# Input projection and attention of a layer: the order of four projection units, of the gate chain and of three weight splits is changed

### What does this kernel compute?

```python
u = rms_norm_2(h, norm1_gain[l])
proj = u @ w_in[l]
gq, gk, gv, gg, zf, zb, aq, ak, av = jnp.split(proj, split_points, axis=-1)
o_gla = gla_group(gq, gk, gv, gg, zf, zb, ...)
o_att = gqa_group(aq, ak, av, ...)
h = h + jnp.concatenate([o_gla, o_att], axis=-1) @ w_out[l]
h = h + hier_moe(rms_norm_2(h, norm2_gain[l]), ...)

# gla_group: both directions, chunks of 64 tokens
la = log_sigmoid(z @ up + bias) / GLA_GATE_NORM          # b: its running sum in a chunk
scores = where(mask, (qf * exp(b - b_ref)) @ (kf * exp(b_ref - b)).T, 0)
o = scores @ vf + (qf * exp(b)) @ states                 # states: decayed sums of (kf*exp(b_last-b)).T @ vf
return rms_norm_2(o_f + o_b, out_gain) * silu(g)

# gqa_group: 8 query heads, 2 key heads, width 64
qh, kh = rope(rms_norm_2(q)) * dh**-0.5, rope(rms_norm_2(k))
return rms_norm_2(softmax(qh @ kh.T) @ vh, out_gain)
```

### What does the change do?

Units 6 and 7 become gv and units 8 and 9 become gg, with PSUM banks 4 and 5 for gv and 6 and 7 for gg; the banks of the linear attention's scores, keys and states are exchanged to fit. TensorE's transposes of aq and ak come ahead of units 8 and 9 and not between them. On VectorE the low split of unit 7 and the read of gq and gk come ahead of the gate chain (L1385 to L1387) and the low split of unit 8 comes ahead of its second part (L1393); the low splits of units 10 and 11 move from inside the attention loop to ahead of it, and that of unit 12 from behind the loop to head 5. On ScalarE the splits and the Silu move in the same sense. The wait of the linear attention's norm for GpSimd's power moves to head 6 as a whole, through a helper that stood before:

The zero matmuls of heads 1 to 4 are left out. The diff without the exchanged bank numbers and the tables of semaphore counts:

```diff
@@ win_pe
         by_channel(pe, u + 5, 3, xT)
         pe.wait_ge(*mark("qk_read", 1))
-        halves(6, 6, 0)
-        halves(7, 6, 1)
-        halves(8, 4, 0)
+        halves(6, 4, 0)
+        halves(7, 4, 1)
         pe.wait_ge(s("qk"), 1)
         pe.wait_ge(*mark("gate_read", 1))
...
         last.then_inc(s("akT"), 1)
-        halves(9, 4, 1)
+        halves(8, 6, 0)
+        halves(9, 6, 1)
         gqa_pe(pe)
@@ gla_scores_pe, gla_keys_pe
-        pe.wait_ge(*mark("sg_read", 1))
+        pe.wait_ge(*mark("gv_read", 1))
...
-        pe.wait_ge(*mark("gv_read", 1))
+        pe.wait_ge(*mark("sg_read", 1))
@@ win_act
         act.activation(blk(3), blk(5), ACT.Ln, bias=1.0).then_inc(s("softplus"), 1)
         ahead_hi(act, u + 5)
-        ahead_hi(act, u + 6)
-        act.wait_ge(s("used"), u + 8)
-        for tt in range(TT):
-            last = act.activation(wk(SG + 512 * tt, 512), bank(6 + tt), ACT.Silu, scale=row_scale(tt))
-        last.then_inc(s("sg_read"), 1)
-        ahead_hi(act, u + 7)
         act.wait_ge(*mark("aqT", 1))
         act.activation(xw(QT, 1024), ps[:, 0:2, :].rearrange("p b n -> p (b n)"), ACT.Copy)
         act.wait_ge(*mark("akT", 1))
         act.activation(wk(KT, T), bank(2, T), ACT.Copy).then_inc(s("akt"), 1)
+        ahead_hi(act, u + 6)
         act.wait_ge(*mark("d1d3", 1))
...
-        act.wait_ge(s("used"), u + 10)
+        act.wait_ge(s("used"), u + 8)
         for tt in range(TT):
             last = act.activation(wk(GV + 512 * tt, 512), bank(4 + tt), ACT.Copy, scale=row_scale(tt))
         last.then_inc(s("gv_read"), 1)
+        ahead_hi(act, u + 7)
+        ahead_hi(act, u + 8)
+        act.wait_ge(s("used"), u + 10)
+        for tt in range(TT):
+            last = act.activation(wk(SG + 512 * tt, 512), bank(6 + tt), ACT.Silu, scale=row_scale(tt))
+        last.then_inc(s("sg_read"), 1)
         gqa_act(act)
@@ win_dve
         ahead_lo(dve, u + 3)
-        dve.wait_ge(*mark("gate_read", 1))
-        dve.tensor_scalar(blk(4), blk(2), 0.0, 1.0 / 16, ALU.min, ALU.mult)
-        dve_step(dve, dve.tensor_scalar(blk(3), blk(2), -1.0, None, ALU.mult))
-        dve.tensor_tensor(blk(3), blk(3), blk(2), ALU.max).then_inc(s("absx"), 1)
         ahead_lo(dve, u + 4)
         dve.wait_ge(s("used"), u + 6)
         dve.tensor_tensor(wk(GQ, 1024).rearrange("p (q t) -> p q t", q=4), ps[:, 2:4, :].rearrange("p b (q t) -> p (b q) t", q=2),
                           rb2(4), ALU.mult).then_inc(s("gqk_read"), 1)
+
+        dve.wait_ge(*mark("gate_read", 1))
+        dve.wait_ge(*mark("gqk_read", 1))
+        dve.tensor_scalar(blk(4), blk(2), 0.0, 1.0 / 16, ALU.min, ALU.mult)
+        dve_step(dve, dve.tensor_scalar(blk(3), blk(2), -1.0, None, ALU.mult))
+        dve.tensor_tensor(blk(3), blk(3), blk(2), ALU.max).then_inc(s("absx"), 1)
+        dve.tensor_scalar(wk(GQ, 512), wk(GQ, 512), DK ** -0.5, None, ALU.mult)
+        ahead_lo(dve, u + 5)
         dve.wait_ge(*mark("softplus", 1))
         dve_step(dve, dve.scalar_tensor_tensor(blk(2), blk(3), -1.0 / 16, blk(4), ALU.mult, ALU.add))
...
-        ahead_lo(dve, u + 5)
+        ahead_lo(dve, u + 6)
...
-        ahead_lo(dve, u + 6)
...
         last.then_inc(s("d1d3"), 1)
-        dve.wait_ge(*mark("gqk_read", 1))
-        dve_step(dve, dve.tensor_scalar(wk(GQ, 512), wk(GQ, 512), DK ** -0.5, None, ALU.mult))
...
         dve_step(dve, last)
+        ahead_lo(dve, u + 7)
+        ahead_lo(dve, u + 8)
         gqa_dve(dve)
@@ gqa_pe
-                keep_busy(pe, 4, P_BANK)
+                if t > 4:
+                    keep_busy(pe, 4, P_BANK)
@@ gqa_act
-                ahead_hi(act, U_WIN + 8)
@@ gqa_dve
-            if t == 1:
-                ahead_lo(dve, U_WIN + 7)
-            if t == 3:
-                ahead_lo(dve, U_WIN + 8)
...
             if t == 5:
                 weighted(0)
+                ahead_lo(dve, U_WIN + 9)
+            if t == 6:
                 dve.wait_ge(*mark("g_ssq", 1))
-                dve.tensor_scalar(small[:, 72:80], small[:, 64:72], 1.0 / DV, EPS, ALU.mult, ALU.add).then_inc(s("all_mean"), 1)
-            if t == 6:
-                dve.wait_ge(*mark("g_rstd", 1))
+                rstd_dve(dve, "g", [(64, 8, DV)], 72, 8)
...
         weighted(1)
-        ahead_lo(dve, U_WIN + 9)
@@ packed_weights
-    out["win_units"] = columns(w, [2080, 1568, 1824, 0, 256, 1024, 1280, 512, 768], 256)
+    out["win_units"] = columns(w, [2080, 1568, 1824, 0, 256] + [512 + 256 * q for q in range(4)], 256)
```

More of the change, by code:

```diff
@@ L151, in program @@
             ("win_pe", [("logits", 1), ("aqT", 1), ("akT", 1), ("gscores", 1), ("kl_T", 1), ("kv", 1), ("own", 1), ("past", 1)]),
-            ("win_dve", [("zt", 1), ("absx", 1), ("gqk_read", 1), ("d1d3", 1), ("qe_ke", 1), ("kl", 1), ("masked", 1), ("states", 1), ("osum", 1)]),
-            ("win_act", [("qk_read", 1), ("gate_read", 1), ("softplus", 1), ("sg_read", 1), ("e", 4), ("gv_read", 1), ("klt", 1), ("past_read", 1)])):
+            ("win_dve", [("zt", 1), ("gqk_read", 1), ("absx", 1), ("d1d3", 1), ("qe_ke", 1), ("kl", 1), ("masked", 1), ("states", 1), ("osum", 1)]),
+            ("win_act", [("qk_read", 1), ("gate_read", 1), ("softplus", 1), ("e", 4), ("gv_read", 1), ("sg_read", 1), ("klt", 1), ("past_read", 1)])):
         base = 0
@@ L1197, in gla_scores_pe @@
                         half = slice(64 * (n % 2), 64 * (n % 2) + 64)
-                        last = pe.matmul(ps[half, 6 + par, c:c + CH], work[rows, A[1] + at:A[1] + at + CH],
+                        last = pe.matmul(ps[half, 4 + par, c:c + CH], work[rows, A[1] + at:A[1] + at + CH],
                                          work[rows, A[0] + at:A[0] + at + CH], start=True, stop=True, skip_group_check=True)
@@ L1207, in gla_keys_pe @@
                 for r in range(2):
-                    last = pe.transpose(bank(4 + d, P, P * (2 * tt + r)), wk(A[8] + 512 * d + T * r + P * tt, P), ident)
+                    last = pe.transpose(bank(6 + d, P, P * (2 * tt + r)), wk(A[8] + 512 * d + T * r + P * tt, P), ident)
         last.then_inc(s("kl_T"), 1)
@@ L1219, in gla_kv_pe @@
                     for par in range(2):
-                        b = 6 - 2 * odd + d
+                        b = 4 + 2 * odd + d
                         c = ((n // 2) * 2 + r) * DV
@@ L1446, in gla_masked_dve @@
                     dst = work[rows, A[(3, 7)[d]]:A[(3, 7)[d]] + 1024].rearrange("p (g c) -> p g c", c=2 * P)[:, :, par * P + 64 * half:par * P + 64 * half + 64]
-                    src = ps[rows, 6 + par, 256 * d:256 * d + 256].rearrange("p (g c) -> p g c", c=64)
+                    src = ps[rows, 4 + par, 256 * d:256 * d + 256].rearrange("p (g c) -> p g c", c=64)
                     last = dve.copy_predicated(dst, mask, src)
@@ L1455, in added @@
         def added(d, n, r):
-            return bank(6 - 2 * (n % 2) + d, DV, ((n // 2) * 2 + r) * DV)
+            return bank(4 + 2 * (n % 2) + d, DV, ((n // 2) * 2 + r) * DV)
         for q in range(3):
@@ L1580, in gqa_act @@
                 act.wait_ge(*mark("kl_T", 1))
-                act.activation(blk(6), ps[:, 4:6, :].rearrange("p b n -> p (b n)"), ACT.Copy).then_inc(s("klt"), 1)
-                ahead_hi(act, U_WIN + 8)
+                act.activation(blk(6), ps[:, 6:8, :].rearrange("p b n -> p (b n)"), ACT.Copy).then_inc(s("klt"), 1)
             if t == 3:
```

### Where does the old version spend its time?

How to read it: one execution, slowest core, us unless ns; L and a number is a source line. 1 busy time by engine, 2 the same in 40 slices (tenths; PEclk the granted TensorE clock), 3 DMA queues, 4 the chain that set the end, 5 groups by cost and what they waited for, 6 DMA issues and landing times.

```text
span 1715.6 us, 25040 instructions
## 1 busy us (share of the span) xinstructions
PE 1598.4 (93%) x9419; PEld 1004.9 (59%) x9419; DVE 550.9 (32%) x880; ACT 473.3 (28%) x748; POOL 130.7 (8%) x216
## 2 busy tenths in 40 slices
PE   7999999999999999999999999899989999998984
PEld 7989998967999898864443443333333333333331
DVE  5665656674655578441101010101001010010112
ACT  4344343643443456421111111111111111111111
POOL 4000000002000033000000000000000000000010
PEclk9999999999999999999999999999999999999998
DMA  9545553523555542489999999999999999999994
GB/s 370 210 164 189 178 196 111 194 89 115 192 186 182 185 148 100 171 336 422 421 421 420 421 422 422 420 422 421 422 420 421 422 421 422 420 422 420 422 420 173
DMA packets 78237, 528.89 MB, mean 308 GB/s; under 512 B 10655, under 2 KB 10788, under 8 KB 16068
## 3 DMA queue, kind: packets, MB, share of 16 engines
q1 hardware_dynamic: 71856, 517.19, 75.2%
q0 software_dynamic: 6240, 10.37, 1.7%
q10 hardware_dynamic: 52, 0.02, 0.0%
HBM read 519.74 MB, written 7.80 MB: 307 GB/s over the span
## 4 chain that ended last, share of the span: by engine, by line
PE 56%; SPq 22%; DMA 12%; DVE 4%; issue 3%; ACT 2%; POOLq 0%; POOL 0%; DVEq 0%; ACTq 0%
SPq L1908 21%; PE ps L240 11%; PE ps L242 11%; PE ps L241 11%; PE ps L1946 10%; DMA ring<-in_moe_units 10%; PE ps L1955 5%; PE ps L1965 3%; DMA x_slots<-in_moe_units 2%; ACT w_hi L223 1%; PE ps L1973 1%; PE ps L247 1%; DVE w_lo L227 1%; DMA ring<-in_conv_units 0%; PE ps L408 0%
## 5 line engine op out<-in xcount | busy, mean ns | idle before, releaser
L1946 PE MATMUL ps<-ring,work 128*64 128x512 f32 x1208 | 291.9, 613 | 46.8 <-DMA ring<-in_moe_units 31.5
L227 DVE TENSOR_TENSOR w_lo<-ring,w_hi 128x2048 fp32r<-128x2048 f32 (+2 forms) x110 | 248.4, 2261 | 186.6 <-ACT w_hi L223 185.4
L2146 DVE TENSOR_TENSOR work<-ps,work 128x256 f32<-128x256 f32 x64 | 27.2, 425 | 806.8 <-ACT work L2076 806.8
L240 PE MATMUL ps<-xT_hi,w_hi 128*128 128x256 f32 x960 | 270.1, 281 | 3.0 <-DVE xT_lo L484 3.0
L242 PE MATMUL ps<-xT_hi,w_lo 128*128 128x256 f32 x960 | 268.6, 280 | 0.0
L241 PE MATMUL ps<-xT_lo,w_hi 128*128 128x256 f32 x960 | 268.6, 280 | 0.0
L223 ACT ACTIVATE w_hi<-ring 128x2048 fp32r<-128x2048 f32 (+2 forms) x110 | 205.7, 1872 | 192.2 <-PE ps L242 189.3
L1946 PEld LDWEIGHTS ps<-ring,work 128*64 128x64 f32 x1208 | 79.6, 138 | 232.8 <-issue 140.5
L1955 PE MATMUL ps<-ring,work 128*64 128x512 f32 x848 | 195.2, 597 | 4.3 <-DMA ring<-in_moe_units 4.3
L2072 ACT ACTIVATE work<-ps 128x512 f32<-128x512 f32 x64 | 38.2, 597 | 542.6 <-PE ps L1946 542.6
L240 PEld LDWEIGHTS ps<-xT_hi,w_hi 128*128 128x128 f32 x960 | 180.8, 188 | 4.9 <-issue 2.2
(11 more groups left out here) (356 smaller groups left out, 1540.4 us busy)
## 6 DMA issues: line engine op xcount, KB each, us to landing
ring<-in_moe_units SPq DMA_DIRECT2D x257, 1024.0 KB, 27.1
x_slots<-in_moe_units SPq DMA_DIRECT2D x84, 1024.0 KB, 27.0
ring<-in_ffn_units SPq DMA_DIRECT2D x66, 1024.0 KB, 4.7
work<-in_moe_units SPq DMA_DIRECT2D x43, 1024.0 KB, 26.9
ring<-in_conv_units SPq DMA_DIRECT2D x16, 1024.0 KB, 10.7
ring<-in_win_units SPq DMA_DIRECT2D x9, 1024.0 KB, 4.8
ring<-in_wo_units SPq DMA_DIRECT2D x4, 1024.0 KB, 5.6
ring<-in_wout_units SPq DMA_DIRECT2D x4, 1024.0 KB, 4.8
```

The costliest lines, as they stand in the source:

```text
L227: dve.tensor_tensor(w_lo[:, u % SPLIT, 0:n], raw[:, u % RAW, 0:n], w_hi[:, u % SPLIT, 0:n].bitcast(F32), ALU.subtract).then_inc(s("raw_rea ...
L240: pe.matmul(out_ap, stat_hi, mov_hi, start=first, stop=False, skip_group_check=True)
L1946: last = pe.matmul(ps[CAP * half:CAP * half + CAP, b, :], xstat[pair_buf][:, 2 * q + k, CAP * par:CAP * par + CAP], w[:, k, half, :], star ...
```

### How long did it take before?

| | before |
|---|---|
| time, median of 3 runs (range) | 1715.41 us (1714.77 to 1717.24) |
| profiled execution: its time, its span | 1717.24 us, 1715.6 us |
| busy: TensorE, VectorE, ScalarE, GpSimd | 93%, 32%, 28%, 8% |
| DMA, slices 19 to 39 of 40 | 420 to 422 GB/s |
| chain that ended last: TensorE, the SP queue's waits, DMA | 56%, 22%, 12% |

### What did the forecast say?

The gate chain on VectorE and ScalarE was taken to bound the stretch to the first head's maximum, its delay reaching the end through the experts' start; 11.5 - 2.5 + 2 = 11 us slower, 1726.4 us, range 1719 to 1733.

### Did it help?

The kernel now needs 0.67% more time.

| | before | changed |
|---|---|---|
| time, median of 4 runs (range) | 1715.85 us (1714.77 to 1717.24) | 1727.95 us (1723.66 to 1729.23) |
| profiled execution: its time, its span | 1717.24 us, 1715.6 us | 1726.99 us, 1725.4 us |
| instruction packets of the queue q8 | 71 | 35 |

The changed kernel takes 1.0067 of the time before, 95% interval 1.0055 to 1.0080: 12.1 us more by the medians, 9.8 us more between the two profiled spans.

What follows compares the result with a forecast made beforehand.

Steps and rivals of the forecast that it cites:

- VectorE's maximum over the first head's scores: At the start of the attention loop: the first maximum at about 683, from 671.63, 11.5 us late.
- the gate chain's first step: VectorE's L1385, behind unit 7's low split and the gq and gk read: Exp at about 649.3, 5.3 us late.
- its second part 10.6 us late: VectorE's L1393, behind unit 8's low split and softplus: 1.9 and 2.3 us more, at about 656.8 from 647.76.
- the two splits: Two high and two low splits ahead of the attention loop raise the delay from some 6.5 to 11.5 us.
- the delay left at the exponentials between: Between gate chain and loop: one split fewer between scans and exponentials brings the delay down to some 6.5 us.
- The zero matmuls left out: TensorE, heads 1 to 4: four groups, 1.13 us each, 4.5 in all; 2.5 counted, as heads 1 and 3 wait anyway.
- The third split and the power: Heads 5 and 6: the split of unit 12 and GpSimd's exposed power add some 2 us on the last heads.
- A later start of the experts: From the experts to the end: the end moves with the start of the experts, nearly one to one.
- The gate: Ahead of the experts: weight loads stand still up to 17.9 us until TensorE reads the first; DMA is full after.
- The direction: Whole kernel: slower, chance 0.90, against 0.06 for faster and 0.04 for the same.

### Why was the prediction right in its time, and wrong in four of its terms?

The main cause of the 12.1 us is the place of three weight splits, and of one wait behind the third. The change took the splits of two units of the output projection out of heads 1 and 3 of the attention loop and put them ahead of the loop, put the split of a third unit into head 5 and, behind it, the whole wait for GpSimd's power into head 6. With these put back alone, and all else as changed, the kernel took 0.9978 of the time before (0.9964 to 0.9993) in place of 1.0067, and the first expert's matmul came at 758.87 us in place of 772.02 (754.80 before the change). That is more than the 12.1 us, since both of these kernels are spared some 7 us in the experts that the kernel before pays (fourth point).

The forecast was 1726.4 us, the time 1727.95 us. It is close by luck in part: errors of both signs nearly cancel.

- **VectorE's maximum over the first head's scores, with which the attention loop begins, was to come 11.5 us late; it came 8.95 us late.** The chain of causes was as said: the gate chain's first step 5.7 us late, its second part 10.6 us late (9 forecast), then the two splits, 4.49 us on VectorE in front of the first maximum. The term that was mis-sized is the delay left at the exponentials between, forecast as 6.5 us: ScalarE's first one came at 669.08 us in place of 665.52, 3.6 us late. What got shorter on the way there: the 16 scans took 4.9 us before and 3.0 us after, the eight sums behind them 3.74 and 1.65 us. Before, GpSimd worked on the rope at the same time (until 658.4 us); the scans were 0.85 to 0.92 us each until its additions ended at 651.4 us and 0.26 us from then on. In the changed kernel the scans come at 659.6 us, when GpSimd is done, and take 0.27 to 0.29 us. With only VectorE's order of gate chain and splits put back they lay beside the additions again, with 0.85 to 0.91 us until these ended. The Trainium skill, "SBUF — State Buffer", section "Who interferes with whom", says that a VectorE instruction with two SBUF inputs contends with a GpSimd instruction that reads SBUF. The trace agrees for the scans beside the additions, with 0.85 to 0.92 against 0.26 us; beside GpSimd's power, which reads 20 columns, they took 0.26 us too.

- **The zero matmuls left out were counted as four groups and 2.5 us given back; in the changed kernel's profile the heads gave nothing back.** The change leaves out five groups: the fifth stood in front of the linear attention's scores, where TensorE now waited 2.63 us for ScalarE, and then 4.38 us for the first head's exponentials, as the first maximum is late. In the changed kernel TensorE has 5.2 us of work from 672 to 684 us, where it had 10.5. Its granted clock was 1.00 up to 673 us and 0.50 from 675 to 697 us, the lower level of 1.2 GHz, where it had been 1.00 all along. From the first maximum to VectorE's division behind head 4 it took 31.0 us in place of 27.1. The step that failed is taking part of the price of a filler, 1.13 us for four, as the gain of leaving it out, with TensorE's clock put at nothing. How much the clock takes differs between executions: in a profile of a kernel with the same program up to the end of the heads it was 0.92 from 684 to 711 us, where the changed kernel's profile has 0.69, and the same stretch took 25.45 us, 1.6 us less than before. So the 0.86 and the heads of 38.4 in place of 41.0 us that were measured with four groups put back do not show what these are worth there. In the kernel before, leaving four groups out cost 2.0 us of the heads (34.0 us at a clock of 0.87 in one profile, 32.0 us at 1.00 in four). And the missing zeros alone do not set the clock: with the splits put back and the zeros still out it was 0.99 from 684 to 711 us, and in the profiled execution of a kernel in which only the order of splits and gate chain on VectorE was put back it was 1.00.

- **The third split and the power were counted as 2 us in heads 5 and 6; they cost 5.1 us.** From the division behind head 4 to the last maximum it took 4.94 us before and 10.02 us changed. The forecast gave 2 us for both. It left out that VectorE, which runs in order, also waits for ScalarE's half of that split (2.00 us idle), and the power came to 1.76 us of idle time where it had been 0.88. With the splits and the power put back the stretch was 4.94 us again; in the four profiles with them as changed it was 9.2 to 10.0 us.

- **A later start of the experts was to be passed on nearly one to one; 17.2 us of start became 9.8 us between the profiled executions.** The gate is as said: the loads stand still for 17.9 us until TensorE reads the first unit, in both kernels, and DMA is full behind it. In the five kernels with 35 or 36 packets of instructions the part from the first expert to the end took 953.0 to 953.9 us, with starts from 756.66 to 772.06 us, so there a later start was passed on in full. The step that failed is taking that part as the same in the two kernels: the kernel before spends some 7 us in the experts that the changed one does not, 960.8 us from the first expert to the end against 953.4 us. Its trace shows TensorE four times without an instruction, 15.0 us in all, once at each of the loop's four back jumps, with 71 packets of instructions in place of 35: nine more for each of these waits. The kernel before, run again, had the same 71 packets and four waits and took 960.3 us. With only a delay of 62 zero matmuls put ahead of the experts it had 36 packets, no such wait and took 953.9 us there. And the changed kernel, given 28 short matmuls ahead of the loop and so another position of it, had 71 packets, four waits and 960.5 us, and took 1.0113 of the time before (1.0087 to 1.0138) in place of 1.0067: some 8 us more, of which the short matmuls account for about 2 by the estimate made from the 3.2 us that they took and the 1.3 us for which TensorE had waited there. So the change's own price is nearer 17 us by this estimate, and 6 to 7 of them are given back by where the loop comes to lie.

The direction rested on the first point, which held. The size, 11 us forecast and 12.1 us measured, is 9.0 + 3.9 + 5.1 + 0.8 - 1.5 - 7.4 = 9.9 us by the profiled executions, against 11.5 - 2.5 + 2 = 11 us in the forecast. The medians are about 2 us above the profiled difference; executions of the changed kernel spread by 5.6 us in these four runs (1723.66 to 1729.23), and the one with the shortest time had the highest granted clock over the whole run (0.989, the 1728.44 and 1729.23 us ones 0.983; the profiled one had 0.985).

What stays open: which positions of the loop lead to the loads. Counted in matmuls and their weight loads on TensorE ahead of the loop, against the kernel before, 32 instructions fewer, 40 fewer (the changed kernel) and 124 more made them go; 16 more and 32 more did not; and with four of the five groups of zero matmuls put back into the changed kernel, 8 fewer, one wait of the four was left. The Trainium skill, "Runtime: NRT & Kernel Launch", section "Instruction fetch mechanics", says that TensorE has an instruction memory of 128 KiB, refilled in blocks of 16 KiB, and that a taken branch whose target is not in the current window of pages forces a DMA before the engine can go on. The trace agrees on the size of a packet (1.16 MB in 71 packets, 16.3 KB each) and on a wait at the back jump (2.7 to 4.5 us each). That the loop just fits the memory from some positions and not from others is a guess that no run here tests. How the four waits, of 15 us, come to 7 us of time was not traced either: TensorE waits less for weights in the same kernel (31.5 against 38.8 us for those in the ring).

### What carries over to other kernels?

Work that an in-order engine does "ahead" is paid by whatever stands behind it: inside heads 1 and 3, where VectorE waited 3.5 and 3.6 us for TensorE behind them, two low splits were nearly free; ahead of the loop, and with the third split and the wait for GpSimd in its last heads, they cost 13 us of start. Ask also what waits behind a wait: ScalarE's half of a split, and TensorE's clock after an idle stretch. Where a program has a long loop, look at the instruction packets and at the waits for issue in it before a difference of some us is put down to an edit that does not touch the loop; two profiles that differ there are not comparable by their times alone. And before a clock or a stretch is put down to an edit, look at a second profile of the same program: here two executions of the same heads took 35.5 and 41.0 us.

### What did the runs show of the hardware?

- An unrolled loop of TensorE can be read from memory again at each back jump or not at all, by programs that differ only ahead of it: 71 or 35 packets of instructions, 960 to 961 us or 953 to 954 us for the same experts. The kernel before had 71 in both of its profiles.
- TensorE's granted clock fell from 1.00 to 0.50 around a wait of 2.63 us, at 671.8 to 674.4 us, and was 0.50 up to 697 us, although TensorE was busy for all of the 13 us from 684 us on; from 704 to 711 us it was 1.00 again. It differs between executions of the same program: 0.69 and 0.92 in the mean from 684 to 711 us. At the lower level four transposes took 1.04 us, at the higher 0.45 us.
- VectorE's scans of 64 columns took 0.85 to 0.92 us beside GpSimd's additions and 0.26 us without.
